# A hybrid transformer block on eight cores: two runs of 32 rows for each core, norm vectors spread by VectorE, fills at the first turns, and a small product behind each MLP slot

**Profiler page.** One profiled execution on the slowest core, in us unless ns is written; L12 is line 12 of the kernel. 1 busy time (PEld: TensorE's weight loads), 2 busy tenths in 40 slices (PEclk: granted clock), 3 DMA queues, 4 the chain that ended last, 5 costly groups with the idle time before them and its releaser, 6 DMA issues.

```text
span 336.3 us, 5225 instructions; the slowest of 8 cores (331.9 to 336.3 us)
## 1 busy us (share of the span) xinstructions
PE 313.9 (93%) x1948; PEld 178.8 (53%) x1948; DVE 114.9 (34%) x202; ACT 104.9 (31%) x167; POOL 33.8 (10%) x52
## 2 busy tenths in 40 slices
PE   2599999999999999999899999999798999999993
PEld 0455664565446466666788846888236333333331
DVE  0852565764761746351533172211103000000001
ACT  4732438928555491321322061100023000000001
POOL 2023000203003047050000040000000000000000
PEclk9969999999999999999999999999979988888887
DMA  6999999999968699999999969929999999999950
GB/s 183 323 330 339 295 282 356 348 334 344 338 200 247 186 306 322 344 336 285 328 351 337 323 186 287 333 88 279 301 344 354 335 352 341 341 354 339 347 187 33
DMA packets 15404, 99.53 MB, mean 296 GB/s; under 512 B 1866, under 2 KB 1994, under 8 KB 4500
## 3 DMA queue, kind: packets, MB, share of 16 engines
q1 hardware_dynamic: 13680, 94.12, 85.1%
q0 software_dynamic: 832, 2.38, 2.7%
q10 hardware_dynamic: 868, 2.71, 2.4%
HBM read 98.94 MB, written 0.26 MB: 295 GB/s over the span
## 4 chain that ended last, share of the span: by engine, by line
PE 84%; DVE 7%; issue 4%; ACT 2%; DMA 1%; DVEq 0%; ACTq 0%
PE ps L947 36%; PE ps L937 11%; PE ps L938 10%; PE ps L939 10%; PE ps L954 4%; PE ps L1165 3%; PE ps L1015 2%; PE ps L1137 2%; PE ps L988 2%; PE ps L976 1%; DMA u<-x_win 1%; PE ps L1074 1%; DVE u L696 1%; DVE fox_pT L688 1%; ACT ps L527 1%
## 5 line engine op out<-in xcount | busy, mean ns | idle before, releaser
L947 PE MATMUL ps<-raw,own 128*64 128x512 f32 x160 | 38.8, 623 | 0.0
L947 PE MATMUL ps<-raw,hidden 128*64 128x512 f32 x128 | 34.4, 700 | 0.0
L947 PE MATMUL ps<-raw,u2T 128*64 128x512 f32 x128 | 33.5, 684 | 0.0
L776 DVE SCALAR_TENSOR_TENSOR xc<-ps,params,xc 128x511 f32<-128x511 f32 (+2 forms) x24 | 17.9, 748 | 30.6 <-ACT xc L590 28.9
L937 PE MATMUL ps<-uT,lru_hi 128*128 128x512 f32 x64 | 26.0, 406 | 0.0
L938 PE MATMUL ps<-uT,lru_hi 128*128 128x512 f32 x64 | 25.0, 390 | 0.0
L939 PE MATMUL ps<-uT,lru_lo 128*128 128x512 f32 x64 | 25.0, 390 | 0.0
L947 PEld LDWEIGHTS ps<-raw,own 128*64 128x64 f32 x160 | 10.6, 140 | 23.1 <-issue 23.1
L947 PEld LDWEIGHTS ps<-raw,hidden 128*64 128x64 f32 x128 | 10.3, 157 | 22.1 <-issue 22.1
L947 PEld LDWEIGHTS ps<-raw,u2T 128*64 128x64 f32 x128 | 10.0, 153 | 20.7 <-issue 20.5
L450 POOL TENSOR_TENSOR lru_x<-lru_x,lru_t 128x512 f32<-128x512 f32 x8 | 10.1, 1290 | 80.6 <-ACT lru_t L640 80.6
(11 more groups left out here) (210 smaller groups left out, 496.2 us busy)
## 6 DMA issues: line engine op xcount, KB each, us to landing
raw<-stream SPq DMA_DIRECT2D x84, 1024.0 KB, 19.3
lru_raw<-lru_w ACTq DMA_DIRECT2D x5, 512.0 KB, 9.8
u<-x_win SPq DMA_DIRECT2D x4, 512.0 KB, 7.3
lru_raw<-lru_w SPq DMA_DIRECT2D x3, 512.0 KB, 16.3
wri_raw<-w_ri SPq DMA_DIRECT2D x1, 1024.0 KB, 20.8
mem_in<-mem SPq DMA_DIRECT2D x2, 512.0 KB, 39.3
gate<-b_gate POOLq DMA_DIRECT2D x6, 128.0 KB, 17.0
g_mem_all<-g_mem POOLq DMA_DIRECT2D x1, 512.0 KB, 12.1
```

Of the source, the lines that this page charges most:

```text
L776: ins = V.scalar_tensor_tensor(out=xc[b % 2][:, s:T], in0=ps[:, 4 + b % 2, 0:T - s], scalar=cols[:, CW + CONV_W - 1 - s, b:b + 1], in1=xc[ ...
L947: ins = mm(ps[h * OWN:(h + 1) * OWN, bank], rows_k[:, kk], raw[BUFFER[n]][:, c:c + HALF], start=first and kk == 0, stop=last and kk == 1)
```

**Starting point.**

| | us |
|---|---|
| median of 3 runs (lowest, highest) | 337.28 (337.12, 337.96) |
| the profiled execution's own time | 337.88 |
| its span on the slowest core, core 0 | 336.3 |
| spans of the other cores | 331.9 to 336.0 |
| TensorE busy / weight loads busy | 313.9 / 178.8 |
| VectorE / ScalarE / POOL busy | 114.9 / 104.9 / 33.8 |
| read from HBM by the core | 98.94 MB, 295 GB/s over the span |

**Reference program.**

```python
u = rms_norm(h, g_pre); z = u @ w_in
y_a = rg_lru(causal_depthwise_conv(z[LRU columns]), ...)      # a gated recurrence over the rows
y_b = forgetting_attention(q, k, v, log_f)                    # 8 heads, causal, decay added to the logits
y_c = memory_attention(mq, mem_k, mem_v)                      # 4 heads over rms_norm(mem, g_mem) @ w_mem_kv
gates = sigmoid(z[gate columns] + b_gate)                     # three of 1024 columns
merged = gates[0] * (y_a @ w_pa) + gates[1] * (y_b @ w_pb) + gates[2] * (y_c @ w_pc)
h = h + rms_norm(merged @ w_o, g_post)
h = h + rms_norm(square(relu(rms_norm(h, g_mlp_pre) @ w_up)) @ w_down, g_mlp_post)
```

**Change tried.** Each core's own rows become two runs of 32 (RUN): the 32 rows that end at row 256 of the window (EARLY), and the 32 that end at 512. The host gives each core the fitting rows of x and puts the result back in order. The queries of early rows need 256 keys only: scores 0 and 1 take the late rows of heads 0 to 3 and 4 to 7 with 512 keys, scores 2 and 3 the early rows with 256 (S_AT, S_KEYS). In the mix, key tiles 2 and 3 meet the late half of the pairs alone. High and low parts of u go where the turned window lay (split_rows). pc slots 0 and 1 move ahead between the wk slots and scores.

Norm weights and gate biases come as columns of 32 partitions (g_mix_cols 16 KB, spread_cols 64 KB, both on ScalarE's queue), and VectorE spreads them by 32 x 32 block transposes of a broadcast column: g_mix_all in the step gain, g_mem_all and the biases in the new step spread behind split 1, the three later ones ahead of merged for pa. POOL's 13 DMAs and TensorE's two products for g_mix go.

TensorE does 16 fills at its start, and 4, 4 and 8 ahead of turns 1, 2 and 3. Behind each MLP slot but the last it does a product of one row and one weight column with 32 columns (rest).

The diff, cut to its core:

```diff
...
-LATE_BUFFERS = {8: NUMBER["wmv", 1] + 0.5, 9: NUMBER["wmv", 1] + 0.5, 10: NUMBER["pc", 1] + 0.5, 11: NUMBER["pc", 1] + 0.5,
+LATE_BUFFERS = {8: NUMBER["wmv", 1] + 0.5, 9: NUMBER["wmv", 1] + 0.5, 10: NUMBER["pc", 2] + 0.5, 11: NUMBER["pc", 2] + 0.5,
...
+S_AT = (EARLY, EARLY + P, 0, P)
+S_KEYS = (T, T, EARLY, EARLY)
+S_AFTER_WK = (4, 8, 8, 8)
...
-FILL_BANK = 1
-FILL = {"post": 2, "first_sum": 9, "second_sum": 4, "turned": 4}
+FILL_BANK, REST_BANK, REST = 1, 0, 32
+FILL = {"start": 16, 1: 4, 2: 4, 3: 8, "post": 2, "first_sum": 9, "second_sum": 4, "turned": 4}
...
-STEPS += [("decay", 0), ("wmv", 3), ("nat", "yc"), ("wk", 0), ("nat_turn", "yc"), ("wk", 1), ("scores", 0), ("wk", 2), ("scores", 1)]
-STEPS += [("wk", 3), ("scores", 2), ("scores", 3)]
-STEPS += four("pc")[:2] + [("u_hl", j) for j in range(NT)]
-STEPS += [("prob_turn", b) for b in range(3)] + [("pc", 2), ("prob_turn", 3), ("pc", 3)]
+STEPS += [("decay", 0), ("wmv", 3), ("nat", "yc"), ("wk", 0), ("nat_turn", "yc"), ("wk", 1), ("pc", 0), ("wk", 2), ("scores", 0)]
+STEPS += [("wk", 3), ("pc", 1), ("scores", 1), ("u_hl", 3), ("u_hl", 2), ("scores", 2), ("scores", 3), ("u_hl", 0)]
+STEPS += [("prob_turn", 0), ("prob_turn", 1), ("u_hl", 1), ("pc", 2), ("prob_turn", 2), ("prob_turn", 3), ("pc", 3)]
...
-            for h in range(2):
-                act.dma_start(g_mix_row[h * OWN:h * OWN + 1], gains["g_mix_pre"][:, h * HALF:(h + 1) * HALF]).then_inc(g_mix_landed, 16)
+            act.dma_start(g_mix_cols[:], g_mix_in).then_inc(g_mix_landed, 16)
             nc.scalar.preload_act_table(ACT.Sqrt)
             act.dma_start(params[:], params_in).then_inc(params_landed, 16)
+            act.dma_start(spread_cols[:], spread_in).then_inc(spread_landed, 16)
...
+            def spread(dst, columns):
+
+                blocks = columns.shape[-1]
+                return V.transpose(dst.rearrange("p (b n) -> p b n", n=RUN), columns.unsqueeze(2).broadcast_to([P, blocks, RUN]))
+
...
+            def rest():
+
+                mm(ps[0:1, REST_BANK, 0:REST], ones[0:1, 0:1], ones[0:1, 0:REST], start=True, stop=True)
+
...
             pe.wait_ge(consts_ready, 3)
+            fill("start")
...
                     half_gemm(number, u2T[:, 2 * i:2 * i + 2], UP_BANK[c], i == 0, i == 3)
+                    rest()
...
                     half_gemm(number, hidden[:, c, 2 * i:2 * i + 2], DN_BANK, c == 0 and i == 0, c == 3 and i == 3)
+                    if (name, i) != ("dn3", 3):
+                        rest()
...
                 elif name == "turn":
+                    if i in FILL:
+                        fill(i)
                     turn(i)
...
                     for k in range(KD):
-                        product(dst, lambda w: fox_q[:, w, k, i * P:(i + 1) * P], lambda w: uT[:, w, k], k == 0, False)
-                    mm(dst, head_of_r[:, i * P:(i + 1) * P], c_rows[:], start=False, stop=True).then_inc(fs_done, 1)
+                        product(dst, lambda w: fox_q[:, w, k, c], lambda w: uT[:, w, k, keys], k == 0, False)
+                    mm(dst, head_of_r[:, c], c_rows[:, keys], start=False, stop=True).then_inc(fs_done, 1)
...
+                    late, early, both = slice(EARLY, T), slice(0, EARLY), slice(0, T)
+                    for j, columns in ((2, late), (3, late), (0, late), (0, early), (1, both)):
+                        if i == 0 and j == 2:
+                            pe.wait_ge(ft_lo, 2)
+                            pe.wait_ge(u_hl_lo, 1)
+                        elif i == 0 and j == 3:
+                            pe.wait_ge(u_hl_lo_pool, 1)
+                        elif i == 0:
+                            pe.wait_ge(ft_lo, 4)
+                            pe.wait_ge(u_hl_lo, j + 2)
+                        ins = product(ps[:, 4 + i % 4, columns], lambda w: uT[:, w, i, j * P:(j + 1) * P],
+                                      lambda w: fox_pT[:, w, j, columns], j == 2, j == 1)
                     ins.then_inc(mix_done, 1)
...
```

More of the change, by code:

```diff
@@ L33 @@
 OWN = T // NCORES
+RUN = OWN // 2
+EARLY = T // 2
 NT = T // P
@@ L691, in norm @@
                 x = u[:, X_TILE[n]] if n < NT else mem_in[:, n - NT]
-                gain, there, value = (g_mix_all, g_mix_ready, 1) if n < NT else (g_mem_all, g_mem_landed, 16)
+                gain, there, value = (g_mix_all, g_mix_ready, 1) if n < NT else (g_mem_all, g_mem_ready, 1)
                 dve.wait_ge(norm_std, n + 1)
@@ L736, in branch_sum @@
                 if g == "pa":
+                    for n, dst in enumerate((g_post, g_pre2, g_post2)):
+                        spread(dst[:], late_cols[:, n]).then_inc(late_ready, 1)
+                    dve.wait_ge(late_ready, 3)
                     V.scalar_tensor_tensor(out=merged[:], in0=gate[:, b], scalar=1.0, in1=out, op0=ALU.add,
@@ L795, in _ @@
                     norm(i)
+                elif name == "gain":
+                    dve.wait_ge(g_mix_landed, 16)
+                    spread(g_mix_all[:], g_mix_cols[:]).then_inc(g_mix_ready, 1)
+                elif name == "spread":
+                    dve.wait_ge(spread_landed, 16)
+                    spread(g_mem_all[:], g_mem_cols).then_inc(g_mem_ready, 1)
+                    for n in range(3):
+                        spread(gate[:, n], b_gate_cols[:, n]).then_inc(bias_ready, 1)
                 elif name == "split" and i:
@@ L905, in _ @@
                     link(V.tensor_copy(head_of_r[:], head_of[:]))
-                    link(V.tensor_copy(c_rows[OWN:P, T - OWN:T], causal[OWN:P]))
+                    for half in range(2):
+                        r, c = slice(OWN + half * RUN, OWN + (half + 1) * RUN), (half + 1) * EARLY
+                        link(V.tensor_copy(c_rows[r, c - RUN:c], causal[r, half * RUN:(half + 1) * RUN]))
                 elif name == "tri":
@@ L1029, in _ @@
                     half_gemm(number, rows_t[:, 2 * i:2 * i + 2], BANK[name], i == 0, i == 3)
-                elif name == "gain":
-                    pe.wait_ge(g_mix_landed, 32)
-                    for h in range(2):
-                        r = slice(h * OWN, h * OWN + 1)
-                        ins = mm(ps[:, GAIN_BANK + h], ones[r], g_mix_row[r], start=True, stop=True)
-                    ins.then_inc(g_mix_spread, 1)
                 elif name == "nat_turn":
@@ L1273 @@
                                                                    by_block(a["lru_lambda"][0])]
+    whole = lambda v: np.tile(v.reshape(D // RUN, RUN).T, (P // RUN, 1))
+    in_halves = lambda v: np.concatenate([np.tile(h.reshape(HALF // RUN, RUN).T, (OWN // RUN, 1)) for h in np.split(v, 2)])
     same = {
@@ L1298 @@
     r = run_bass_kernel_spmd(nc, in_maps, core_ids=list(range(NCORES)))
-    return np.concatenate([np.concatenate(np.split(r.results[core]["y"], 2), axis=1) for core in range(NCORES)])[None]
+    rows = [np.concatenate(np.split(r.results[core]["y"], 2), axis=1) for core in range(NCORES)]
+    return np.concatenate([y[half * RUN:(half + 1) * RUN] for half in range(2) for y in rows])[None]
```

155 lines of the change are left out of this document (77 added, 78 removed).

**Predicted.** TensorE was taken to set the pace, at a fallen MLP clock, the weight stream 3.4 us behind; 330.7 - 11 - 12.2 + 9.3 = 316.8, plus 5.6 for the norm, gave 323 us in median terms, range 319 to 334.

**After the run.** The kernel now needs 3.4% less time.

The changed kernel takes 326.18 us (median of four; 325.44 to 326.22, and one of 334.42), the kernel before beside it 337.2: a ratio of 0.9664, 95% interval 0.9637 to 0.9691. In a second series five more executions gave 326.19 (325.40 to 326.54) and 0.9658 (0.9634 to 0.9681). The forecast was 323.

What follows compares the result with a forecast made beforehand.

Steps and rivals of the forecast that it cites:

- Mix's end: Sum up to the mix's end: start -2.0, scores -5.4, mix -4.8, four transposes -0.4, VectorE stall +1.7: -11 us, at 215.
- the mix itself: Mix steps: 12 products of 512 columns become 12 of 256 and 3 of 512, 8 x 0.60 = -4.8 us.
- the start: First turns: fills hold the clock at 2.4 GHz, first LRU product at 20.55 instead of 22.56, -2.0 us; bounds 0 and +2.8.
- The VectorE stall: Between scores and mix: TensorE waits about 2.4 us for VectorE, +1.7 us more than before; bounds -0.7 and +4.
- The spreads: Norm-weight and bias spreads on VectorE in place of 13 POOL broadcasts: no cost; 2.0 MB less streamed, worth nothing by itself.
- The rest: Behind 31 MLP slots: each rest costs 0.30 us for the tile-shape change, +9.3 us; bounds 0.05 and 0.41 each.
- The clock: From about 265.6 us to the last slot: rests keep the clock at 2.4 GHz instead of 0.81, -12.2 us.
- both nearly meet, TensorE last: Kernel's end: TensorE ends its last slot at 316.8, the stream lands at 314.1 and its last slot ends at 315.8.
- (d): Rival: rests nearly free, clock full, the stream ends the kernel at 322.4 us; included in the full-clock chance of 0.55.
- (a): Rival, chance 0.17: the clock falls as before, rests cost 0.05 to 0.32 us each; 328 to 336, some 334.
- (b): Rival, chance 0.13: the clock falls and a rest costs 0.41 us, 12.7 in all, eating all 11 gained; 339 us.
- (c): Rival, chance 0.15: the clock is full for part of the MLP or on one die alone; 326 to 331 us.

Runs made afterwards that it cites:

- the kernel with two early loads: The changed kernel, rests kept, with one MLP weight buffer moved and one added so two loads issue after mix step 4, not 8: 324.88 us, ratio 0.9625.

**Why the prediction was right, and where it was not.**

The direction, the size (11.1 us of the 14.3 forecast) and the range held, and most of the steps of the sum came. But the gain came by the stream, which the sum had second, and some terms met by luck.

**Mix's end: right in sum, in part by luck.** Forecast -11; on core 3 it came from 227.7 to 216.5, -11.2. By parts: from the first LRU product to the first mix product -7.3 (183.5 to 176.2; forecast -5.4 - 0.4 + 1.7 = -4.1), the mix itself -3.7 (22.0 to 18.3; forecast -4.8, of which 0.8 goes to its second wait for VectorE), the start -0.25 on this core. The forecast of -2.0 for the start is what core 2 shows (22.25 to 20.23); over the cores the last went from 23.18 to 22.02. The window tiles' landings, which vary from core to core, and the first fills set the rest. The VectorE stall was forecast at 2.4 and is 1.4, of which 0.58 stands ahead of the mix. The forecast did not have a stop that the kernel before had ahead of scores 0, with a fallen clock behind it (core 3: timeline, then a window as in the earlier trace rows; the other seven cores had 1.00 there):

```profile
166.29 0.27 PE L954 MATMUL ps<-qT,raw 128*64 128x64 f32 x2 [1.68 <-issue]
```
```profile
168.00:170.00 2.00, 2.00 (x6) 1.52 (x6) 0.06 (x1) 0.00 (x0) 0.00 (x0) 0.50 1.03 356
```

After the change a pc slot and a wk slot fill that place, the wait is 0.36 us, the clock stays at 1.00, and scores 0 take 5.9 us for 7.5: some 2.9 us gained on core 3. With 1.8 less of the stall, and 1.3 lost to the spreads (below), -4.1 becomes the -7.3 measured, but for 0.2. So -11 was met because terms that the forecast lacked cancel others. No run takes the two runs of 32 or the new order of steps alone: what each is worth is read from these stretches.

**The spreads: not nothing.** "The three late ones (1.8 us) stand ahead of merged for pa, which the text of the kernel needs only at wk 0" was a step that failed. Merged isn't late, but the gate sum behind it on VectorE is, then ScalarE's copy behind that, and TensorE loses 1.3 us at 149 on core 0 and, with smaller waits, 2.2 by the MLP. With the transfers back, the mix ended 1.7 us sooner on average over the cores (213.9 for 215.6), though the time's gain is within the noise. The other half of the step held while the stream had its pause: 2.0 MB more cost nothing visible then, and once the pause was gone perhaps some 1.8 us (97.7 for 95.9).

**The rest: right.** 2.01 against 1.74 us a slot, 0.27 (0.29 from with to without in the last experiments), forecast 0.30. In the slot's own shape it is 0.1. The Trainium skill ("TensorEngine Tiling (Array Packing)", Tiling Modes, Key Properties) says that a change of tiling mode drains the engine; the two prices agree with it.

**The clock: right, but not as time.** With rests behind every slot the granted clock stayed up. Counted over executions with at least one pair:

| | with a pair | of |
|---|---|---|
| kernel before | 28 | 39 |
| no rests (three kernels) | 11 | 15 |
| every second slot | 3 | 4 |
| own tile shape (two kernels) | 6 | 13 |
| full rests, to the end or to dn1 (six kernels, the changed one twice) | 1 | 33 |

The one is the changed kernel's execution of 334.42: cores 6 and 7 at 0.955 took 332.9 and 332.3, the other six 320.8 to 325.8; both the low clock and the rests are paid there. So the rests make a fall rarer, but do not exclude it; what in a rest does it is not shown. The Trainium skill ("TensorE: Matmul & The Clock Gate", Part 1) tells of a limiter that takes a whole die to 13/16 under dense products; the level agrees (0.81), but here two cores of a die often fell while the other two had 0.99 (0.955 and 0.957 against 0.990 and 0.998, rests in the slot's own shape).

What failed is the worth. The 12.2 is right as TensorE's own gain (32 slots of 2.12 us came down to 1.74), and "TensorE ends the last slot at 330.7 - 11 - 12.2 + 9.3 = 316.8" nearly so: by the pace of the kernel with two early loads, where nothing is waited for (66.7 us from the first MLP slot to the last one's end), TensorE alone would end at an estimated 316.7. But "both nearly meet, TensorE last" is wrong. The forecast took the stream from core 0, the slowest by span; core 3, 1.66 us behind it at the mix's end, set the stream. From its first load after the mix to its last landing were 99.9 us before (227.8 to 327.7) and 100.0 after (216.57 to 316.54). The stream thus ended at 316.5 and its slot, waiting, at 318.6: 2.8 over the 315.8 forecast for it, and 1.8 over the 316.8 that was to end the kernel. The tail was 5.3 in place of 5.6, and the median stood 0.7 over the profiled execution where before it stood 0.6 under: 1.8 - 0.3 + 1.3 = 2.8, and 0.4 more because the sum is 323.4 before it is rounded. That is the miss of 3.2. All of the 11 us gained is the stream's restart 11.2 us sooner; the 12 from the clock and the 9 for the rests bear on TensorE, which was no longer last. That the number still came near is luck of a kind: two limits lay within 2 us of each other, so the wrong one gave nearly the same sum.

**The rivals.** (d), the stream as the end, was the case, though not because the rests were cheap. (a) is the one execution of 334.42, at its price of 334. (b), 339, did not come. (c) has the measured time in its range of 326 to 331, but not its condition: the clock was full on all cores.

**What to carry to other kernels.**

Where two limits end within a few us of each other, take each from the core on which it is worst, and price a speed-up of one only up to the other: here 12 us of TensorE's time at the fallen clock were worth at most 0.3 in the kernel before (median 337.59 with a pair, 337.28 without). An instruction put on an engine with idle time isn't free because its own result is wanted late; ask who is queued behind it, on that engine and on the next. And when the last wait of the chain is a transfer, look for the gap in the DMA line, not at the transfer: two loads issued some 8 us sooner took 1.3 us off, where the rests alone, taken out of the changed kernel or put into the one before, moved the time by nothing that stands clear of noise.

**What the runs showed of the hardware that was not expected.**

Without any edit the granted clock of the MLP differs from execution to execution and by pairs of cores: 28 of 39 executions of the kernel before had a pair, and in 16 of these it was one pair on one die, with its neighbours at 0.98 and more. In the profiled execution without fills the clock of core 3 went from 1.00 to 0.81 at about 256 us, as the MLP's slots began without a break, and stayed there to the end. Once rests had kept it up to 302 us, eight slots without rests ran at 1.74 us in the profiled execution, and no core's mean clock was under 0.990 in any of the four. Why a given pair falls and another doesn't, and how many rests would do, stays open.
